# A mixture-of-experts step whose outputs go to HBM by expert slot instead of by token and choice

## The diff under test

The output of a tile is now written whole, all 96 slots, by a plain DMA of SyncE into `y_slots`, which is ordered by slot. After the last tile GpSimd gathers the rows back with 12 indirect DMAs, one for each choice of each 128 tokens, into a ring of six buffers of 128 rows (512 KB), and VectorE adds them one by one. The table holds only the token of each slot; an empty slot holds the number of its partition, so the gather of a tile's token rows reads 96 rows for every tile, without a bounds check. The slots of the 16 tiles behind the first 32 are filled with zeros in HBM, 6.3 MB in each layer, by one DMA that GpSimd issues before the mixers' last products.

```diff
@@ -305,7 +305,6 @@
 TILES_MAX = T * P // CAP
 assert TILES_MAX == 4 and MORE % 2
 NT = NE + MORE + 1
-NO_ROW = 1 << 20
 
 
 BANK_XT, BANK_GU, BANK_AT, BANK_Y = 0, 2, 4, 5
@@ ...
+        zero_row = kT[:, 2560:2560 + D]
@@ -497,13 +497,11 @@
         xg = zf[:, 7680:9728].rearrange("p (s n) -> p s n", s=2)
         xT_split = [hTr[:, i * 2 * KD * CAP:(i + 1) * 2 * KD * CAP].rearrange("p (s k n) -> p s k n", s=2, k=KD) for i in range(2)]
         yrow = zf[:, 11776:13824].rearrange("p (s n) -> p s n", s=2)
-        ybuf = W[:, :].rearrange("p (t k n) -> p t k n", t=T, k=TOPK)
+        ybuf = zf[:, 7680:13824].rearrange("p (s n) -> p s n", s=6)
 
         slot_f, weight, slot_u = vm[:, 1024:1036], vm[:, 1036:1048], vm[:, 1048:1060].bitcast(U32)
-        choice_f = vm[:, 1500:1500 + 2 * T * TOPK].rearrange("p (i w) -> p i w", w=2)
-        choice = vm[:, 1526:1526 + 2 * T * TOPK].bitcast(U32).rearrange("p (i w) -> p i w", w=2)
-        table = vm[:, 1552:1552 + 2 * NT].bitcast(U32).rearrange("p (i w) -> p i w", w=2)
-        out_index = vm[:, 1650:1652].bitcast(U32)
+        token_f, token_u = vm[:, 1060:1063], vm[:, 1063:1066].bitcast(U32)
+        tokens = vm[:, 1068:1068 + NT].bitcast(U32)
         index = vm[:, 1120:1122].bitcast(U32)
         expert_f, expert_u = vm[:, 1124:1124 + NT], vm[:, 1172:1172 + NT].bitcast(U32)
         turns_f, turns_u = vm[:, 1220:1221], vm[:, 1221:1222].bitcast(U32)
@@ -733,7 +731,18 @@
                     sp.wait_ge(*filled(("gu", 0)))
                     load_gate_up(0, expert("w_exp_gu", 2))
 
+                    for e in range(2):
+                        sp.sem_inc(S[f"y_written{e}"], 16)
                     turns = turns_of(sp)
+
+                    def write_rows(turn, e, less=(0, 0)):
+
+                        sp.wait_ge(*job_emptied(turn, e, "y0", less[0]))
+                        sp.sem_inc(S["sp_steps"], 1)
+                        sp.wait_ge(*job_emptied(turn, e, "y1", less[1]))
+                        sp.sem_inc(S["sp_steps"], 1)
+                        dst = a["y_slots"].rearrange("(p i) n -> p i n", i=NT)[:, bass.ds(turn * 2 + e, 1), :].rearrange("p o n -> p (o n)")
+                        sp.dma_start(dst, yrow[0:CAP, e, :]).then_inc(S[f"y_written{e}"], 16)
 
                     def expert_of(tile):
                         sp.sem_inc(S["sp_steps"], 1)
@@ -751,16 +760,13 @@
                                 load_gate_up(1 - e, weights, (1,))
                             sp.wait_ge(*job_filled(turn, e, "y1"))
                             load_down(e, expert("w_exp_down", expert_of(tile + 2)))
+                            write_rows(turn, e)
 
                     with sp.Fori(0, turns - 2) as turn:
                         steps(turn)
                     steps(turns - 2, last=True)
                     for e in range(2):
-                        sp.wait_ge(S[f"y_written{e}"], turns * 16 + 16)
-                        sp.sem_inc(S["sp_steps"], 1)
-                    for t in range(T):
-                        src = a["y_rows"][t * P * TOPK:(t + 1) * P * TOPK].rearrange("(p k) n -> p (k n)", k=TOPK)
-                        sp.dma_start(ybuf[:, t].rearrange("p k n -> p (k n)"), src).then_inc(S[f"y_landed{t}"], 16)
+                        write_rows(turns - 1, e, (0, LESS["dve"][e]))
 
 
                 @block.gpsimd
@@ -877,8 +883,10 @@
                                             ).then_inc(S["head_normed"], 1)
 
 
-                    for e in range(2):
-                        pool.dma_start(a["y_rows"][T * P * TOPK:, e * P:(e + 1) * P], const[0:1, 0:128]).then_inc(S[f"y_written{e}"], 16)
+                    nc.gpsimd.memset(zero_row, 0.0).then_inc(S["zeros_ready"], 1)
+                    pool.wait_ge(S["zeros_ready"], 1)
+                    pool.dma_start(a["y_slots"].rearrange("(p i) n -> p i n", i=NT)[:, NE:, :],
+                                   zero_row[0:CAP, None, :].to_broadcast([CAP, NT - NE, D])).then_inc(S["zeros_out"], 16)
 
                     def fetch_gates(n):
 
@@ -892,6 +900,7 @@
                     nc.gpsimd.memset(ones, 1.0).then_inc(S["ones_ready"], 1)
 
                     pool.wait_ge(*filled(("mgT", KD // 2)))
+                    pool.wait_ge(S["zeros_out"], 16)
                     fetch_gates(0)
                     pool.wait_ge(*filled(("gu", "s", 0)))
                     fetch_gates(1)
@@ -900,55 +909,42 @@
                     pool.wait_ge(S["slots_ready"], 1)
                     for i in range(T * TOPK):
                         pool.indirect_dma_start(a["slot_tokens"], bass.IndirectOffsetOnAxis(ap=slot_u[:, i:i + 1], axis=0),
-                                                choice[:, i], None).then_inc(S["slots_out"], 16)
+                                                token_u[:, i // TOPK:i // TOPK + 1], None).then_inc(S["slots_out"], 16)
                     pool.wait_ge(S["slots_out"], 16 * T * TOPK)
-                    pool.dma_start(table[0:CAP].rearrange("p i w -> p (i w)"), a["slot_tokens"].rearrange("(p i) o -> p (i o)", i=NT)
-                                   ).then_inc(S["table_in"], 16)
+                    pool.dma_start(tokens[0:CAP], a["slot_tokens"].rearrange("(p i) o -> p (i o)", i=NT)).then_inc(S["table_in"], 16)
                     pool.wait_ge(S["table_in"], 16)
                     pool.wait_ge(S["rows_out"], 16 * T)
 
-                    def of_tile(tile, word):
-                        return table[0:CAP, tile:tile + 1, word] if isinstance(tile, int) else table[0:CAP, bass.ds(tile, 1), word]
-
-                    def write_rows(turn, e, less=0):
-
-                        pool.wait_ge(*job_emptied(turn, e, "y0"))
-                        pool.sem_inc(S["gathers"], 1)
-                        pool.wait_ge(*job_emptied(turn, e, "y1", less))
-                        pool.sem_inc(S["gathers"], 1)
-                        nc.gpsimd.tensor_copy(out_index[0:CAP, e:e + 1], of_tile(turn * 2 + e, 1)).then_inc(S["out_index_copied"], 1)
-                        pool.wait_ge(S["out_index_copied"], turn * 2 + e + 1 + AHEAD)
-                        pool.sem_inc(S["gathers"], 1)
-                        pool.indirect_dma_start(a["y_rows"], bass.IndirectOffsetOnAxis(ap=out_index[0:CAP, e:e + 1], axis=0),
-                                                yrow[0:CAP, e, :], None, bounds_check=T * P * TOPK - 1, oob_is_err=False
-                                                ).then_inc(S[f"y_written{e}"], 16)
-
                     def gather(tile, e, n):
 
-                        nc.gpsimd.tensor_copy(index[0:CAP, e:e + 1], of_tile(tile, 0)).then_inc(S[f"index_copied{e}"], 1)
+                        col = tokens[0:CAP, tile:tile + 1] if isinstance(tile, int) else tokens[0:CAP, bass.ds(tile, 1)]
+                        nc.gpsimd.tensor_copy(index[0:CAP, e:e + 1], col).then_inc(S[f"index_copied{e}"], 1)
                         pool.wait_ge(S[f"index_copied{e}"], n)
                         pool.sem_inc(S["gathers"], 1)
                         pool.indirect_dma_start(xg[0:CAP, e, :], None, a["token_rows"],
-                                                bass.IndirectOffsetOnAxis(ap=index[0:CAP, e:e + 1], axis=0),
-                                                bounds_check=T * P - 1, oob_is_err=False).then_inc(S[f"x_landed{e}"], 16)
+                                                bass.IndirectOffsetOnAxis(ap=index[0:CAP, e:e + 1], axis=0)).then_inc(S[f"x_landed{e}"], 16)
 
                     for e in range(2):
                         gather(e, e, 1)
                     for e in range(2):
                         pool.wait_ge(*filled(("xt", e, 1)))
                         gather(2 + e, e, 2)
-                    pool.sem_inc(S["out_index_copied"], AHEAD)
                     turns = turns_of(pool)
                     with pool.Fori(0, turns - 2) as turn:
                         for e in range(2):
                             pool.wait_ge(*job_filled(turn, e, "xt1"))
                             gather(turn * 2 + e + 4, e, turn + 3)
-                            write_rows(turn, e)
+
                     for e in range(2):
-                        write_rows(turns - 2, e)
-                    for e in range(2):
-                        write_rows(turns - 1, e, LESS["dve"][e])
+                        pool.wait_ge(S[f"y_written{e}"], turns * 16 + 16)
+                        pool.sem_inc(S["gathers"], 1)
+                    for i in range(T * TOPK):
+                        if i >= 6:
+                            pool.wait_ge(S["summed"], i - 5)
+                        pool.indirect_dma_start(ybuf[:, i % 6, :], None, a["y_slots"],
+                                                bass.IndirectOffsetOnAxis(ap=slot_u[:, i:i + 1], axis=0)).then_inc(S[f"y_landed{i % 6}"], 16)
                     pool.wait_ge(S["cache_out"], 16 * 8)
+                    pool.wait_ge(S["summed"], T * TOPK)
 
 
                 @block.scalar
@@ -1702,16 +1698,9 @@
                     link(V.reciprocal(mu[:, 0:3], mu[:, 0:3]))
```

(36 more changed lines are left out.)

## What the kernel has to compute

```python
def moe(h, lp):
    ...
    _, eidx = lax.top_k(masked, TOP_K)
    w = jnp.take_along_axis(scores, eidx, axis=-1)
    w = w / jnp.sum(w, axis=-1, keepdims=True) * ROUTE_SCALE
    combine = jnp.sum(jax.nn.one_hot(eidx, N_EXPERTS, dtype=jnp.float32) * w[..., None], axis=1)
    gu = jnp.einsum('nd,edf->nef', t, lp['w_exp_gu'])
    a = jax.nn.silu(gu[..., :EXPERT_FF]) * gu[..., EXPERT_FF:]
    a = (a * combine[..., None].astype(a.dtype)).reshape(-1, N_EXPERTS * EXPERT_FF)
    routed = a @ lp['w_exp_down'].reshape(N_EXPERTS * EXPERT_FF, D_MODEL)
    ...
    return (routed + shared).reshape(B, T, D)
```

## Where the time went without the edit

| | |
|---|---|
| median of 3 runs | 2117.09 us |
| lowest, highest | 2116.91, 2118.55 us |
| the profiled execution: time, span | 2117.09, 2115.5 us |
| busy PE, PEld, DVE, ACT, POOL | 1874.5, 1322.4, 1140.9, 886.2, 425.4 us |
| PE in the chain that ended last | 35% of the span |
| loads of expert weights, both layers | 192 of 1024 KB |
| indirect writes of `y_rows`, both layers | 64 |
| loads of `y_rows`, both layers | 6 of 2048 KB |

### Profiler output for the unedited kernel

The page is one execution under the profiler, slowest core; times in us unless marked ns, Lnnn a source line. Parts: engine busy times, 40 slices in busy tenths (PEclk is TensorE's granted clock), DMA queues, the critical chain, the costliest instruction groups (busy, mean ns, idle before and its releaser), DMA issues. The chain is left out here.

```text
span 2115.5 us, 26897 instructions
## 1 busy us (share of the span) xinstructions
PE 1874.5 (89%) x8784; PEld 1322.4 (63%) x8784; DVE 1140.9 (54%) x1670; ACT 886.2 (42%) x1510; POOL 425.4 (20%) x485
## 2 busy tenths in 40 slices
PE   6998998999978999999169989989999779999990
PEld 3886666888764666555038866568887646655550
DVE  2345557444545666665523455575444556666655
ACT  3342346433342555554133423464333525555541
POOL 2003312400004222332120042114000042333320
PEclk9999998999999999999589999989999999999995
DMA  8433271343434899998374423704334349999973
GB/s 297 155 122 114 88 252 27 111 138 120 139 143 148 327 346 344 340 344 293 128 271 143 137 96 118 242 7 130 120 123 156 147 150 326 350 345 341 343 265 155
DMA packets 114892, 419.97 MB, mean 199 GB/s; under 512 B 18992, under 2 KB 26768, under 8 KB 82544
## 3 DMA queue, kind: packets, MB, share of 16 engines
q1 hardware_dynamic: 90368, 372.28, 50.1%
q0 software_dynamic: 20928, 40.06, 6.2%
q10 hardware_dynamic: 3504, 6.43, 0.8%
HBM read 411.77 MB, written 32.18 MB: 210 GB/s over the span
## 5 line engine op out<-in xcount | busy, mean ns | idle before, releaser
L1381 DVE TENSOR_TENSOR W_split<-W,W_split 128x2048 fp32r<-128x2048 f32 (+3 forms) x96 | 224.7, 2343 | 407.5 <-ACT W_split L1022 407.5
L1890 PE MATMUL psum<-W_split,qT_split 128*128 128x512 f32 (+3 forms) x1536 | 405.3, 376 | 8.3 <-ACT hT L991 8.1
L1022 ACT ACTIVATE W_split<-W 128x2048 fp32r<-128x2048 f32 (+3 forms) x96 | 175.9, 1838 | 406.1 <-PE psum L1890 370.5
L1890 PEld LDWEIGHTS psum<-W_split,qT_split 128*128 128x128 f32 x1536 | 284.9, 190 | 57.8 <-ACT hT L991 8.7
L1890 PE MATMUL psum<-W_split,scratch_split 128*128 128x512 f32 x864 | 275.4, 391 | 0.6 <-DVE hT_split L1376 0.6
L1830 PE MATMUL psum<-W,zf 128*96 128x512 f32 (+1 forms) x560 | 257.0, 602 | 14.9 <-ACT zf L1282 11.8
L1779 DVE TENSOR_TENSOR W_split<-W,qT_split 128x2048 fp32r<-128x2048 f32 x64 | 146.7, 2292 | 207.0 <-ACT qT_split L1254 207.0
L1254 ACT ACTIVATE qT_split<-W 128x2048 fp32r<-128x2048 f32 x64 | 122.6, 1916 | 235.1 <-DMA W<-in_w_exp_gu 141.7
L1890 PE MATMUL psum<-W_split,hT_split 128*128 128x512 f32 x576 | 210.1, 392 | 5.8 <-DVE scratch_split L1579 5.8
L2135 PE MATMUL psum<-qT_split,hT_split 128*96 128x512 f32 x512 | 199.5, 451 | 6.3 <-issue 6.3
L2135 PE MATMUL psum<-W_split,hT_split 128*96 128x512 f32 x512 | 203.1, 397 | 0.0
(11 more groups left out here) (317 smaller groups left out, 2652.4 us busy)
## 6 DMA issues: line engine op xcount, KB each, us to landing
W<-in_w_exp_gu SPq DMA_DIRECT2D x128, 1024.0 KB, 10.4
W<-in_w_exp_down SPq DMA_DIRECT2D x64, 1024.0 KB, 9.4
W<-in_w_in SPq DMA_DIRECT2D x60, 1024.0 KB, 5.1
W<-in_w_mod SPq DMA_DIRECT2D x48, 1024.0 KB, 4.9
W<-in_w_br SPq DMA_DIRECT2D x16, 1024.0 KB, 5.1
W<-y_rows SPq DMA_DIRECT2D x6, 2048.0 KB, 13.1
W<-in_w_out SPq DMA_DIRECT2D x8, 1024.0 KB, 5.0
kT<-mod_rows POOLq DMA_DIRECT2D x8, 512.0 KB, 5.3
```

Of the source, the lines that this page charges most:

```text
L1022: nc.scalar.activation(high(j), piece(SPLITS[j]), ACT.Copy).then_inc(S["high_ready"], 1)
L1381: V.tensor_tensor(piece(SPLITS[j], Wr), piece(SPLITS[j]), high(j).bitcast(F32), ALU.subtract).then_inc(S["low_ready"], 1)
L1890: ins = nc.tensor.matmul(bank(job, piece_size(key)[1]), act_part[:, k0 + k, t * P:(t + 1) * P], w_part[:, k, :], start=first and (k, i) == ...
```

## Measured

The edit cost 0.57% of the run time.

| | before | after |
|---|---|---|
| median | 2117.09 us | 2129.36 us |
| lowest to highest, 11 runs each | 2115.26 to 2121.05 | 2119.91 to 2142.24 |
| span of the profiled execution | 2115.5 us | 2135.6 us |
| moved by the DMA engines | 419.97 MB | 457.62 MB |

The ratio after / before is 1.0057, with a 95% interval of 1.0037 to 1.0077: the change makes the kernel slower, by 12.3 us between the medians. The forecast was 31 us. The changed kernel also spreads more, and its profiled execution, at 2137.14 us, is 8 us above its median, so its stages are read beside those of the experiments.

The account below looks back on a forecast made before the run. It took TensorE and the DMA engines as both full in the expert stage, so added traffic becomes time. 2 x (23 for bytes + 1 for zeros - 7 for the tail) = +34 us, 2151 us; predicted 2148 us, range 2110 to 2180.

Parts of the forecast that it names:

- the sum: Whole kernel, both layers: 2 x (23 + 1 - 7) = +34 us, giving 2151 us.
- The price of the extra bytes: Expert stage: 12.6 MB more a layer at about 359 GB/s is 35 us, less 12 us: +23 us a layer.
- The deduction: Expert stage: 12 us subtracted for about 5% queue idle of some 320 us and last tiles loading no further weights.
- The strongest counter-case: Expert stage: DMA busy share hides room, fuller tiles fit under TensorE's pace, only tail's gain left: about 2103 us; faster 0.15.
- The tail: After the last eviction: plain write saves about 4 us, smaller first piece some 5, gather issue costs 2: -7 us a layer.
- Zeros: 6.3 MB a layer go out where the DMA engines have room: +1 us a layer.

## Review

### Why the prediction had the direction right and the size wrong

The measured change is +12.3 us, against a forecast of +31 us (the sum said +34). Its main cause is two additions of about 10 us each, with a shorter tail set against them. GpSimd's drain at the end of each layer lost its cover, 2 x 4.5 = 9 us by the trace: leaving out GpSimd's wait for the last sum took the changed kernel from 2129.36 to 2118.89 us. And the gather reads 6.3 MB of empty slots in each layer: leaving them out again made it 10.3 us faster (to 2119.07 us). Both together gave 2108.97 us, 7.4 us under the kernel before, which took 2116.4 us beside it.

**The price of the extra bytes was mis-sized.** The prediction read the busy share of 0.97 at 348 GB/s as a ceiling of about 359 GB/s and charged 12.6 MB a layer (the empty rows that are now read and written) at it, 35 us, less 12 us for idle time: +23 us a layer, +46 in all. That step fails. (The deduction does not fit its own reason either: 5% of 320 us is 16 us, with more to come from the last tiles.) The same 16 engines then moved 377 GB/s in the first layer's stage and 365 in the second's, with a share of 1.02. Before the change TensorE, at 97 to 100 us in 100, set the pace, and the DMA engines followed it: 3.15 MB of weights and twice 48 rows of 4 KB are 3.54 MB a tile, and at one tile in 10.2 us that is 347 GB/s, near the 341 to 348 measured. With all 96 rows it is 3.93 MB, and the DMA engines moved that in 10.4 us (layer 1) and 10.8 us (layer 2). So the stages of the changed kernel's profile are longer by 3.7 and 13.6 us, 17 in all instead of 46, and two other kernels that move the same bytes (the one without the last wait and the one with the writes issued by GpSimd) have 0.6 + 7.0 and 0.5 + 4.9 us. By the medians the whole of the extra traffic, zeros included, cost about 15 us (12.3 less 9 for the drains plus 11.5 for the tails) where 48 were charged. The price was not linear either. With the empty rows written but not read, 3.74 MB a tile, the DMA engines moved 360 to 364 GB/s and the stages were 0.0 to 2.9 us longer than before; the second 6.3 MB a layer, the reads, took the 10.3 us. Whether it is their number of bytes or that they read the same few rows over and over was not separated.

The Trainium skill, "DMA: Bandwidth & Descriptors", section "Where 436 GB/s comes from", gives about 358 GB/s as the limit of HBM per core, a stack's 716 GB/s divided by two cores, and 435 GB/s as that of the fabric. Here one core alone held 377 GB/s over 250 us, so the lower figure did not bind, and the measurement decides.

**How the stage slows down.** In both profiles ScalarE waits longest for the gate and up weights, and TensorE is held where ScalarE's eviction for the down product stands behind it in order. After the change, from 1795 to 2055 us:

```profile
ACT qT_split L1250 <- DMA W<-in_w_exp_gu: 103.7, 23, 5.2
...
PE psum L1818 <- ACT zf L1278: 14.2, 18, 2.0
```

Before the change, from 1780 to 2050 us:

```profile
ACT qT_split L1254 <- DMA W<-in_w_exp_gu: 91.2, 23, 4.9
...
PE psum L1830 <- ACT zf L1282: 4.4, 9, 0.7
```

ScalarE's wait for the weights grew by 12.5 us, TensorE's for ScalarE by 9.8 us in some 260 us, which is most of the second layer's 13.6. That fits a cost that begins only where the slack behind the weights is used up; how much slack there was before is not shown.

**The strongest counter-case held half.** The prediction's own rival said that the busy share hides room and that only the tail's gain would be left, at 2103 us. The room was there, but not enough in the second layer. With the empty rows out of the gather and the drain covered, what was left came nearer to that: 2108.97 us.

**The end of the layer was missed.** The prediction ended its sum at VectorE's last add; the barrier behind it stands in it at nothing, without a reason. The change gave GpSimd a wait for the twelfth sum, 10 us behind its last gather, and a drain of 8.64 us then came after it. The gap from the last residual add to the next layer's first load grew from 6.1 to 10.6 us, 4.5 us in each of two layers; without the wait it was 6.1 us again. The barrier holds all engines in any case, so the wait bought nothing.

**The tail was nearly right.** Forecast -7 us a layer, 9 saved before the first sum and 2 given back; measured -5.7 and -5.8 (from 41.5 and 41.6 to 35.8 us from the last eviction to the last residual add). The first sum came 7.5 us sooner, and about 1.7 us was given back while VectorE waited for pieces of 512 KB. GpSimd issued its gathers in 0.93 to 1.96 us each, about 1.5 us from start to start, beside a busy VectorE; the 1.7 us is near the 2 us set aside for that.

**Zeros and SyncE's order.** The 6.3 MB of zeros were charged 1 us a layer. Up to the end of the first layer's mixers the five profiles with zeros stand between -1.3 and +5.2 us from the kernel before, in the second layer between -2.1 and +2.5, so the zeros are not told from the spread. With the tile writes moved from SyncE to GpSimd at the same bytes the kernel took 2128.39 us instead of 2129.36. Each layer's end was about 1.3 us longer there, behind a longer drain, so SyncE's order can be worth some 3 us, not the 15 of the extra traffic. The Trainium skill, "DMA: Bandwidth & Descriptors", section "Issuing engines are not separate DMA queues", says that DMAs of all issuing engines end up on the same 16 DMA engines; this run agrees: the experts' stage moved 377 and 380 GB/s with the tile writes in GpSimd's queue, and 375 and 381 with them in SyncE's (in the kernel without the last wait).

**The account.** The late drains are +9 us by the trace (10.5 by the medians), reading the empty slots +10.3 us by the medians, the tails -11.5 us by the trace. That leaves 3 to 5 us of the measured +12.3. This rest, found by difference, holds the writes of the empty slots, the zeros and what SyncE's order costs, which no run separated. Why the DMA engines reached 377 GB/s in the first layer's stage and 365 in the second's of the profiled execution also stays open; another execution with the same bytes had 381 and 375.

### What to carry to other kernels

A DMA busy share near 1 is not a ceiling when another engine sets the pace. Look whether that engine is busy all the time: if it is, as TensorE was here at 97 to 100 us in 100, the measured rate is only what it asks for and the true ceiling is not yet seen, so give the extra bytes a range that begins near zero. (Bytes of a step over its time gives the measured rate in either case and decides nothing.) When work moves to another engine, look at what that engine does after it, up to the next barrier: here a redundant wait put an 8.64 us drain behind the last sum, for 4.5 us a layer. And where a padded transfer replaces one that leaves rows out, see whether one side can go on leaving them out, as the indirect gather could here; with its bounds check and without the wait, the same change was 0.4% faster than the kernel before instead of 0.6% slower.

### What the runs showed of the hardware

- GpSimd's drain in front of a barrier took 8.64 us although its last indirect DMA had been issued 10.9 us earlier (1043.28 us, drain at 1054.13) and had landed. Begun earlier, at 1032.51 us with gathers still being issued, it took 12.54 us and was hidden. Where GpSimd had issued the tile writes too, it took 9.87 us. What it spends the time on is not shown.
- The DMA engines' busy share of a stretch came out at 1.00 to 1.02 at 365 to 381 GB/s, and at 0.96 to 0.97 at 341 to 348 GB/s: from 0.96 to 1.02, by 6%, where the rate rose by 11% (341 to 378, first layer, 800 to 900 us).
- The first 6.3 MB that each layer's stage got to move on top of its 3.54 MB a tile left it 0.0 to 2.9 us longer; the next 6.3 MB cost 10.3 us in the two layers together.
